# A fused two-block kernel: the partial sums of an adaptive-norm product finished by VectorE's 32x32 transposes and two grouped folds instead of one TensorE sum per strip

## What was changed

The sum over partitions is taken from PE in two steps. VectorE transposes 32x32 squares, which turns 32 partitions into 32 columns, so that it can add along them.

- A DVE strip: `ada_half` leaves its last sums in bank 6 too; behind its second half one transpose of 128x512 goes from bank 6 to bank 7, and one reduce adds each run of 32 columns, giving 16 columns of `ada_t`. 12 transposes and 12 reduces are added to DVE.
- A PE strip: `ada_turn` on DVE transposes 128x256 from the bank to SBUF and copies the 16 useful columns to `ada_t`, behind the same tiles where the sum stood before (`HEAD_TURN`). 12 transposes and 12 small copies are added to DVE.
- What remains is a sum of four rows 32 apart. `ada_fold` on PE does it for all strips in two groups: eight matmuls (a 128x32 selector `pick` stationary, 20 or 48 columns moving, one for each of four column tiles) behind the second tile of merge iteration 0 for strips 0 to 16, and four of 28 columns behind the second tile of merge iteration 3 for strips 17 to 23. They write bank 2. DVE copies 68 and then 28 columns to `ada` (`ada_folded`).
- Removed: 12 `part_sum` and 12 `ada_sum` on PE, 24 `ada_out` and 12 `ada_part` on ACT. `pick` is made on DVE behind the gates instead of in `set_up`.
- Waits: SP's load `x_again` now also waits for the first fold, since it overwrites `ada_t`; PE's transposes behind the merge wait for the second copy.

```diff
-HEAD_ADA, HEAD_SUM = {(1, 1): 3, (2, 0): 4, (5, 0): 7, (6, 0): 8}, {(2, 0): 3, (2, 1): 4, (5, 1): 7, (6, 1): 8}
+HEAD_ADA, HEAD_TURN = {(1, 1): 3, (2, 0): 4, (5, 0): 7, (6, 0): 8}, {(2, 0): 3, (2, 1): 4, (5, 1): 7, (6, 1): 8}
-FIRST_SUM = {(0, 5): 0, (0, 7): 1, (0, 9): 2, (0, 10): 3, (1, 0): 4}
-MERGE_SUM = {(1, 1): 17, (1, 4): 18, (1, 6): 19, (2, 0): 20, (2, 4): 21, (2, 6): 22, (3, 0): 23}
+MERGE_FOLD = {(0, 1): 0, (3, 1): 1}
...
+            sp.wait_ge(s_adafold, 1)
             sp.dma_start(x_again[:, :, :], t["x"][0, :, :].rearrange("(n p) d -> p n d", p=P)).then_inc(s_x2, 16)
...
-                            v.scalar_tensor_tensor(part if k < KT - 1 else acc[:, o, :], w[:, x, :], c, part,
-                                                   ALU.mult, ALU.add).then_inc(s_ada, 1)
+                            v.scalar_tensor_tensor(part, w[:, x, :], c, part, ALU.mult, ALU.add).then_inc(s_ada, 1)
+                if half:
+                    dve.wait_ge(s_ada, ada_count(n))
+                    if n:
+                        dve.wait_ge(s_adaev, evacuated(n))
+                    v.transpose(ps[:, 7, :], ps[:, 6, :]).then_inc(s_adatn, 1)
+                    dve.wait_ge(s_adatn, n + 1)
+                    t_of, x = (ada_t[0], n) if n < N_FIRST else (ada_t[2], n - N_HEAD)
+                    v.tensor_reduce(t_of[:, x, :], ps[:, 7, :].rearrange("p (b r) -> p b r", r=32), AX.X, ALU.add).then_inc(s_adaev, 1)
+
+            def ada_turn(a, bank):
+                dve.wait_ge(s_ada, ada_count(a))
+                dve.wait_ge(s_adaev, a)
+                v.transpose(ada_turned[:, :], ps[:, bank, 0:STRIP]).then_inc(s_adatn, 1)
+                dve.wait_ge(s_adatn, a + 1)
+                v.tensor_copy(ada_t[1][:, a - N_FIRST, :].rearrange("p (b o) -> p b o", o=2),
+                              ada_turned[:, :].rearrange("p (b r) -> p b r", r=32)[:, :, 0:2]).then_inc(s_adaev, 1)
...
+            def ada_folded(n):
+                c = slice(4 * N_HEAD, 4 * N_ADA) if n else slice(0, 4 * N_HEAD)
+                dve.wait_ge(s_adafold, n + 1)
+                v.tensor_copy(ada[:, c], ps[:, 2, c]).then_inc(s_adaev, 1)
...
+            def ada_fold(n):
+                if n == 0:
+                    pe.wait_ge(s_adaev, N_HEAD + 1)
+                    pe.wait_ge(s_y, PAIRS + 1)
+                    parts = [(0, ada_t[0], "p n (o m h) -> p h n m o"), (N_FIRST, ada_t[1], "p n (m h o) -> p h n m o")]
+                else:
+                    pe.wait_ge(s_adaev, evacuated(N_ADA))
+                    parts = [(N_HEAD, ada_t[2], "p n (o m h) -> p h n m o")]
+                for x, rows, order in parts:
+                    of = rows[:, :, :].rearrange(order, m=2, o=2)
+                    for h in range(4):
+                        c = slice(4 * x, 4 * x + 4 * rows.shape[1])
+                        last = mm(ps[32 * h:32 * h + 32, 2, c], pick[:, :], of[:, h], start=True, stop=True)
+                last.then_inc(s_adafold, 1)
```

More of the change, by code:

```diff
@@ L840, in head_tiles @@
                                                  ACT.Copy).then_inc(s_wsum, 1)
-                        if not first and (s, j) in HEAD_SUM:
-                            ada_out(heads.a(it, HEAD_SUM[s, j]), 6 + heads.j(HEAD_SUM[s, j]) % 2)
-                        if not first and (s, j) in HEAD_ADA:
-                            ada_part(heads, it, HEAD_ADA[s, j], 6 + heads.j(HEAD_ADA[s, j]) % 2)
                     if first and s == 0:
@@ L1497, in set_up @@
                                 ALU.mult).then_inc(s_setup, 1)
-                pairs = ident[:, :].rearrange("p (q r) -> p r q", r=32)[:, 0:2, :]
-                v.tensor_reduce(pick2[:, :], pairs, AX.X, ALU.add).then_inc(s_setup, 1)
                 base["n"] = chain["n"]
@@ L1591, in ada_half @@
                     dve.wait_ge(s_aw[half], 16 * (n + 2))
[L1592 removed]
+                    w = ada_half_w[half]
                 else:
                     dve.wait_ge(s_aw[n % 2], 16 * (N_FIRST + (n - N_HEAD) // 2 + 2))
[L1595 removed]
+                    w = k_of(ada_strip_w, n % 2)[:, half * KT // 2:(half + 1) * KT // 2, :]
                 if i == 0:
                     dve.wait_ge(s_setup, 2)
[L1598 to L1599 removed]
+                if n and not half:
+                    dve.wait_ge(s_adatn, n)
                 for x in range(KT // 2):
                     k = half * KT // 2 + x
[L1602 to L1603 removed]
                     for o in range(2):
@@ L1678, in head_tiles @@
                                 ada_half(i)
+                        elif (s, j) in HEAD_TURN:
+                            ada_turn(heads.a(it, HEAD_TURN[s, j]), 6 + heads.j(HEAD_TURN[s, j]) % 2)
                     if first and s == 0:
@@ L1740, in _ @@
             base_m = chain["n"]
+            ada_pick()
             def merge_dve(it):
@@ L2293, in ada_strip @@
                 last.then_inc(s_ada, 1)
-            def ada_sum(ph, it, s, bank):
-                pe.wait_ge(s_adasb, ph.a(it, s) - N_FIRST + 1)
-                for m in range(2):
-                    last = mm(ps[:, bank, STRIP + 2 * m:STRIP + 2 * m + 2], ada_mid(ph, it, s)[:, m * P:(m + 1) * P], pick2[:, :],
-                              start=True, stop=True)
-                last.then_inc(s_adasum, 1)
-            def part_sum(n):
-                pe.wait_ge(s_ada, ada_count(n))
-                if n:
-                    pe.wait_ge(s_adaev, n)
-                if n == N_HEAD:
-                    pe.wait_ge(s_yb, GCH)
-                for m in range(2):
-                    for o in range(2):
-                        c = STRIP + 2 * m + o
-                        last = mm(ps[:, 7, c:c + 1], ada_acc[n >= N_HEAD][:, o, m * P:(m + 1) * P], ones[:, 0:1], start=True, stop=True)
-                last.then_inc(s_adasum, 1)
+            def ada_fold(n):
[12 more added lines that the diff above has]
+                last.then_inc(s_adafold, 1)
             def gla(g, step):
@@ L2393, in head_tiles @@
                             gla(it - 1, tt + 1)
-                        if (it, tt) in FIRST_SUM:
-                            part_sum(FIRST_SUM[it, tt])
                         if first and tt == 3:
                             weight_sums()
-                            pe.wait_ge(s_setup, 3)
-                        if not first and (s, j) in HEAD_SUM:
-                            ada_sum(heads, it, HEAD_SUM[s, j], 6 + heads.j(HEAD_SUM[s, j]) % 2)
+                            pe.wait_ge(s_setup, 2)
                         if not first and (s, j) in HEAD_ADA:
```

53 lines of the change are left out of this document (22 added, 31 removed).

## What the kernel has to compute

```python
def modulate(x, g, shift, scale):
    return rmsnorm(x, g) * (1 + scale) + shift

for i in range(DEPTH_2):                     # two layers
    g_norm, ada_w, ada_b, mp = layers[i]
    shift, scale, gate = jnp.split(jax.nn.silu(c) @ ada_w + ada_b, 3, axis=-1)
    shift_c, scale_c, gate_c = jnp.split(jax.nn.silu(c_ctx) @ ada_w + ada_b, 3, axis=-1)
    h = modulate(x, g_norm, shift[:, None], scale[:, None])
    hc = modulate(ctx, g_norm, shift_c, scale_c)
```

## Where the time went without the edit

| | |
|---|---|
| runs | 1510.81, 1511.00, 1511.66 us; median 1511.0 |
| profiled execution, its own time | 1512.08 us |
| its span, first to last instruction | 1510.3 us |
| TensorE busy | 1469.5 us, 97% of the span |
| VectorE, ScalarE, GpSimd busy | 792.9, 670.0, 555.5 us |
| mean granted TensorE clock | 0.992 of full speed |
| data moved | 122.48 MB, mean 81 GB/s |

### Profiler output for the unedited kernel

One profiled execution on the slowest core, in us unless ns is written; L12 is line 12 of the kernel. 1 busy time (PEld: TensorE's weight loads), 2 busy tenths in 40 slices (PEclk: granted clock), 3 DMA queues, 4 the chain that ended last, 5 costly groups with the idle time before them and its releaser, 6 DMA issues.

```text
span 1510.3 us, 22129 instructions
## 1 busy us (share of the span) xinstructions
PE 1469.5 (97%) x8848; PEld 1245.4 (82%) x8848; DVE 792.9 (53%) x1501; ACT 670.0 (44%) x1106; POOL 555.5 (37%) x487
## 2 busy tenths in 40 slices
PE   8999999999998999999999999999999999999997
PEld 7888998888887888888788898777788887888876
DVE  3868468177386423560267511677715636555533
ACT  6333243333433242223452132777723537777752
POOL 3434233234334365435543223433432243131241
PEclk9999999999999999999999999999999999999999
DMA  7533314223322135542421220020020230100111
GB/s 225 182 112 112 112 62 157 90 79 117 84 68 70 58 115 193 167 134 80 135 84 37 76 66 29 17 82 22 1 69 18 84 80 18 18 17 3 57 56 56
DMA packets 134918, 122.48 MB, mean 81 GB/s; under 512 B 17844, under 2 KB 130624, under 8 KB 134816
## 3 DMA queue, kind: packets, MB, share of 16 engines
q1 hardware_dynamic: 134702, 121.04, 25.7%
q10 hardware_dynamic: 114, 0.03, 0.0%
HBM read 116.60 MB, written 2.10 MB: 79 GB/s over the span
## 4 chain that ended last, share of the span: by engine, by line
PE 82%; DVE 12%; ACT 3%; issue 2%; POOL 0%; DMA 0%; DVEq 0%; SPq 0%; ACTq 0%
PE ps L2276 10%; PE ps L2278 10%; PE ps L2277 10%; PE ps L2806 3%; PE ps L2337 3%; PE ps L2795 3%; PE ps L2600 3%; PE ps L2497 3%; PE ps L2496 3%; PE ps L2498 3%; PE ps L2365 2%; PE ps L2591 2%; DVE q_two L1532 2%; PE ps L2268 2%; PE ps L2269 2%
## 5 line engine op out<-in xcount | busy, mean ns | idle before, releaser
L1287 POOL TENSOR_TENSOR w_lo<-raw,w_hi 128x512 fp32r<-128x512 f32 (+1 forms) x319 | 421.1, 1351 | 639.8 <-ACT w_hi L752 624.7
L2276 PE MATMUL ps<-h_hi,w_hi 128*128 128x512 f32 x632 | 253.4, 401 | 8.0 <-DVE u_g L1733 4.5
L2278 PE MATMUL ps<-h_hi,w_lo 128*128 128x512 f32 x632 | 247.6, 392 | 0.0
L2277 PE MATMUL ps<-h_lo,w_hi 128*128 128x512 f32 x632 | 247.4, 391 | 0.0
L752 ACT ACTIVATE w_hi<-raw 128x2048 fp32r<-128x2048 f32 (+2 forms) x77 | 144.9, 1882 | 122.4 <-PE ps L2278 52.3
L2276 PEld LDWEIGHTS ps<-h_hi,w_hi 128*128 128x128 f32 x632 | 119.7, 189 | 36.8 <-issue 12.0
L2278 PEld LDWEIGHTS ps<-h_hi,w_lo 128*128 128x128 f32 x632 | 119.3, 189 | 25.7
L2277 PEld LDWEIGHTS ps<-h_lo,w_hi 128*128 128x128 f32 x632 | 119.7, 189 | 23.6 <-issue 0.2
L2158 DVE CUSTOM_DVE_ANT_0 prob_b<-ps,no_mask 128x768 f32<-128x768 f32 x64 | 61.3, 958 | 36.9 <-PE ps L2785 35.8
L2268 PE MATMUL ps<-w_hi,h_hi 128*128 128x256 f32 x256 | 73.6, 287 | 0.0
L2269 PE MATMUL ps<-w_lo,h_hi 128*128 128x256 f32 x256 | 72.4, 283 | 0.0
(11 more groups left out here) (477 smaller groups left out, 3534.1 us busy)
## 6 DMA issues: line engine op xcount, KB each, us to landing
raw<-in_w_in_dram SPq DMA_DIRECT2D x32, 1024.0 KB
raw<-in_ada_w_dram SPq DMA_DIRECT2D x12, 1024.0 KB
raw<-in_a_w_in_dram SPq DMA_DIRECT2D x10, 1024.0 KB
raw<-in_w_in_dram SPq DMA_DIRECT2D x16, 512.0 KB
ada_strip<-in_ada_w_dram SPq DMA_DIRECT2D x7, 1024.0 KB, 5.5
ada_half<-in_ada_w_dram SPq DMA_DIRECT2D x10, 512.0 KB, 4.9
raw<-in_b_w_in_dram SPq DMA_DIRECT2D x5, 1024.0 KB
raw<-in_w_proj_a_dram SPq DMA_DIRECT2D x4, 1024.0 KB
```

Of the source, the lines that this page charges most:

```text
L1287: last = nc.gpsimd.tensor_tensor(w_lo[:, ph.w(s), p], raw[:, s % 2, p], w_hi[:, ph.w(s), p].bitcast(F32), ALU.subtract)
L2276: mm(ps[:, j, :], wh[:, k, c], xh[:, k, :], start=(k == 0), stop=False)
L2277: mm(ps[:, j, :], wh[:, k, c], xl[:, k, :], start=False, stop=False)
L2278: last = mm(ps[:, j, :], wl[:, k, c], xh[:, k, :], start=False, stop=(k == KT - 1))
```

## Timing with the edit

Change in run time: -0.66%.

The changed kernel took 1501.66 us (median of four runs, 1499.85 to 1502.73), the kernel before beside it 1510.9: a ratio of 0.9934, with an interval of 0.9923 to 0.9946, so 9.2 us less. The forecast was 1498.3 in a range of 1495.5 to 1504. Direction and range hold; the gain was put 3.5 us too high.

What follows compares the result with a forecast made beforehand. The prediction took TensorE (PE), busy 97% of the span, as the bound. Its terms -10.9 - 2.7 + 0 + 0.7 + 0.2 = -12.7 us, against the median of 1511.0, gave 1498.3 us, range 1495.5 to 1504.

Steps and rivals of the forecast that it cites:

- four sums of the first pass, less the fifth tile's bank: First pass: four `part_sum` ahead of the first attention step save 3.64 us; the fifth tile's bank, freed late, costs 0.2.
- fifth sum, and the wait for `q_two`: First pass of the heads: the fifth `part_sum` saves 0.91 us; no added wait of PE for `q_two` counted.
- six of twelve `ada_sum`: Head iterations: each sum costs about 0.45 us; two of four per iteration come back, 2.7 us, bounds 0 and 5.4.
- seven sums of the merge, first fold, second fold: Merge: seven `part_sum` save 0.91 us each; first fold costs 0 in PE's idle time for `w_lo`, second 0.7.
- The sums of PE: First pass (five) and merge (seven): each `part_sum` costs PE 0.91 us, twelve 10.9, all counted as gain.
- The rival of cheaper sums: Removed sums' weights load under the neighbours, 0.06 us a record: -6.6 in all, 1504.4 us; chance 0.02.
- The two covers that were named: Each head iteration: the first `ada_sum` stands ahead of PE's 0.2 us wait for DVE, the last ahead of 0.53 for `v_tok`.
- The pairs on DVE: First pass and merge: each of 12 transpose-and-reduce pairs takes 1.49 us, between 1.4 and 3.0; no merge delay.
- Five pairs must then fit into ... 7.44 us: First pass on DVE: pairs may take 1.49 us each before `q_two` makes PE wait; PE waits 5 x (p - 1.49) above it.
- The rival that had DVE as the limit: First pass: pairs of 1.8 to 3.0 us make PE wait 1.6 to 7.6, so 1500 to 1506; chance 0.15.
- The folds: Merge on PE: the first, about 1.0 to 1.2 us, hides in idle time for `w_lo`; the second costs 0.7.
- The later stages, which the change does not touch: Sign of being wrong: stages that the change leaves alone differ in length.

Runs made afterwards that it cites:

- the second set of five: The changed kernel run once more, unaltered: 1500.53 us (1498.78 to 1502.76), ratio 0.993.
- the shifted kernel: The changed kernel with one group of four narrow one-column products (128x32 weights, 0.57 us) added in merge iteration 2, no fillers: 1498.78 us.

## Looking back

### Why the prediction was right in sign and range, and 3 us off in size

By its own steps, against the table of leads:

| step | forecast | measured |
|---|---|---|
| four sums of the first pass, less the fifth tile's bank | -3.6 + 0.2 | -3.51 |
| fifth sum, and the wait for `q_two` | -0.9 + 0 | +0.60 |
| six of twelve `ada_sum` | -2.7 | -2.95 |
| seven sums of the merge, first fold, second fold | -6.4 + 0 + 0.7 | -6.23 |
| places with a half clock, at 450 us and behind the merge | 0 | -1.07 + 2.51 |
| start of the program | 0 | +0.73 |
| sum | -12.7 | -9.92 |

- **The sums of PE: right.** 0.91 was the price; put back by themselves they cost 0.95 each. The rival of cheaper sums is out.
- **Half of `ada_sum`: right in total, in part by luck.** 2.95 for 2.7, but by iteration 0.62, 1.70 and 0.64, where 0.9 each was forecast. The two covers that were named are there: the wait for `v_tok` grew in all three iterations, that for `tot_a` in 1 and 3. In iteration 2, where POOL's split came behind DVE's `kb` and not ahead of it, there is no wait for `tot_a` at all.
- **The pairs on DVE: right by themselves**, 1.38 from the start of the transpose to the end of its turn (50.82 to 52.20 for strip 0) where 1.49 was taken.
- **`q_two`: this step failed.** "Five pairs must then fit into ... 7.44 us ... So I count no wait there." The five pairs did fit. But I moved PE's start forward by 3.64 us and left everything else on DVE as long as it had been. POOL's split follows PE's tiles too, came 2.8 us earlier, and passed from behind the start of the products to ahead of them. They grew by 1.47 us in all, and PE waited 1.20. With the split held back (1.22 each) or the last pair moved (1.3 us gained) this wait is gone. The rival that had DVE as the limit gave this kind of wait, for the wrong reason (a slow pair).
- **The folds: right in place, high in size**: 0.47 for the second (the lead falls from 12.90 to 12.43 over it, between 690 and 704 us) where 0.7 was taken.
- **"The later stages, which the change does not touch": here the prediction named a difference in length as a sign of being wrong, and there is one.** From 704 us to the end the lead lost 2.51, with the same instructions. 3.19 of it lie in one longer stretch of half clock behind the statistics of `x` and 0.51 in another at 947 us, against 1.19 gained by one that fell away at 742 us of the kernel before. The sum had no term for the clock.

That the change is worth about 12 us in the stages that it touches is shown (3.51 - 0.60 + 2.95 + 6.23 = 12.1, without the places of the half clock). How much of that is left at the end hangs, in these traces, on where the half clock falls; the runs of one program lie up to 4 us apart (in the second set of five, the mean granted clock is 0.993 in the two fastest and 0.990 in the two slowest). What sets it stays open: neither the idle time alone (the shifted kernel) nor the work alone (the same kernel's runs from 1498.78 to 1502.76) settles it, and no run was made with the idle time lengthened.

### What to carry to other kernels

When work is taken from the engine that sets the pace, everything that follows that engine moves forward, also on engines off the path. Look for pairs of instructions on VectorE and GpSimd that begin close together, and ask which will be first afterwards: in the traces above, a product of DVE that came first kept its 1.2 us and POOL's took 2.73; where POOL was first with one split behind the other, both were long, 2.29 and 2.26. And a lead won in one stage should be read at the end of that stage; what is left at the end of the program can differ by a few microseconds that belong to the clock and not to the change.

### What had not been expected of the hardware

- The four-byte transpose of 32x32 squares from PSUM to PSUM runs at the pace of a copy: 0.73 us for 128x512; from PSUM to SBUF 0.44 for 128x256. A reduce of 128x512 to 128x16 takes 0.69.
- A one-column group of four products (eight records) costs 0.95 us with 128 stationary columns and 0.57 with 32, between tiles that never wait.
- Two DVE products of 128x1024 took 1.22 each alone and 1.61 and 2.29 beside POOL. The long `kf_new` of the earlier trace rows, 1.51, also lies beside splits of POOL that began ahead of it; the other seven of that kind took 0.47 or 0.48.
- The same stage, behind the same idle time of 1.7 us, ran 3.4 us at half clock in one version of the kernel and 10.2 in another. The price of a stretch depends on its place: 3.4 us more of half clock cost 0.6 at 947 us, 0.8 to 1.1 at 450 and 1.2 at 742, and 6.8 more cost 3.2 behind the statistics.
